# Value products of a self-attention in split fp32r, one step later in the loop

### What is the reference?

```python
def chunk_band_attention(q, k, v, rel_table):
    ...
    s = jnp.einsum('bnqhd,bnkhd->bhnqk', q, kb,
                   preferred_element_type=jnp.float32) * (LA_HD ** -0.5)
    ...
    s = jnp.where(valid[None, None, :, None, :], s + bias[None, :, None], NEG_INF)
    p = jax.nn.softmax(s, axis=-1).astype(v.dtype)
    o = jnp.einsum('bhnqk,bnkhd->bnqhd', p, vb)
    return o.reshape(b_, s_, LA_HEADS * LA_HD)
```

### What was edited?

The values are kept as a high and a low half in fp32r, side by side for each head (64 + 64 columns), as one stationary operand of 128 columns. The turned probabilities too are kept as two halves: ScalarE copies the high one, VectorE subtracts it to get the low one. The value products of a head become four matmuls with the high and four with the low probabilities, all in fp32r, into one PSUM bank, whose two halves of 64 partitions hold the products with the high and with the low values. ScalarE copies one half to SBUF (`out_copy`), VectorE adds the other (`out_sum`), ScalarE then copies the high half of the sum (`out_high`), and VectorE takes the low one from SBUF (`out_low`). A head's value products come one step later (n % 4 == 1), and the steps around them too. The loads of two constants move from GpSimd's queue to ScalarE's, and buffers are laid out anew.

```diff
 def values(h):                                             # TensorE
     bank = acc[:, h % 2, :]
-    pair = slice(2 * HDA * (h // 2), 2 * HDA * (h // 2 + 1))
+    if h == 0:
+        pe.wait_ge(freed_a.sem, freed_a.at(l, FREE_A["att_v"] + CH))
     pe.wait_ge(turned_out.sem, turned_out.at(l, CH * (h + 1)))
     if h >= 2:
-        pe.wait_ge(yc_lo.sem, yc_lo.at(l, h - 1))
+        pe.wait_ge(yc_sum.sem, yc_sum.at(l, h - 1))
+    both = [av[:, j, h, :, :].rearrange("p g d -> p (g d)") for j in range(CH)]
     for j in range(CH):
-        last = mm(bank[:, j * P:SEQ], av[:, j, pair], pt[:, j, j * P:SEQ],
-                  j == 0, j == CH - 1)
+        mm(bank[:, j * P:SEQ], both[j], pt_h[:, j, j * P:SEQ], j == 0, False)
+    pe.wait_ge(turned_low.sem, turned_low.at(l, CH * (h + 1)))
+    for j in range(CH):
+        last = mm(bank[:, j * P:SEQ], both[j], pt_l[:, j, j * P:SEQ], False, j == CH - 1)
     last.then_inc(att_out.sem, 1)
...
 def turn(n):
...
     if n >= 2:
-        pe.wait_ge(turned_out.sem, turned_out.at(l, n - 1))
+        pe.wait_ge(turned_low.sem, turned_low.at(l, n - 1))
...
-    if n and n % CH == 0:
+    if n > CH and n % CH == 1:
         values(n // CH - 1)
...
 def out_copy(h):                                           # ScalarE
     act.wait_ge(att_out.sem, att_out.at(l, h + 1))
+    if h >= 4:
+        act.wait_ge(yc_lo.sem, yc_lo.at(l, h - 3))
     r = head_rows(h)
-    fn(yc_h[r, h // 2, :], acc[r, h % 2, :], ACT.Copy).then_inc(yc_hi.sem, 1)
+    fn(yc_s[r, h // 2 % 2, :], acc[HDA:P, h % 2, :], ACT.Copy).then_inc(yc_part.sem, 1)
+
+def out_high(h):
+    act.wait_ge(yc_sum.sem, yc_sum.at(l, h + 1))
+    r = head_rows(h)
+    fn(yc_h[r, h // 2, :], yc_s[r, h // 2 % 2, :], ACT.Copy).then_inc(yc_hi.sem, 1)
...
+def turned_low_part(n):                                    # VectorE
+    h, i = divmod(n, CH)
+    dve.wait_ge(turned_out.sem, turned_out.at(l, n + 1))
+    low(pt_l[:, 0:i + 1, i * P:(i + 1) * P], tiles(aux[:, 2 + n % 2, :])[:, 0:i + 1, :],
+        pt_h[:, 0:i + 1, i * P:(i + 1) * P]).then_inc(turned_low.sem, 1)
+
+def out_sum(h):
+    dve.wait_ge(yc_part.sem, yc_part.at(l, h + 1))
+    y = yc_s[head_rows(h), h // 2 % 2, :]
+    tt_(y, y, acc[0:HDA, h % 2, :], ALU.add).then_inc(yc_sum.sem, 1)
+
 def out_low(h):
     dve.wait_ge(yc_hi.sem, yc_hi.at(l, h + 1))
     r = head_rows(h)
-    low(yc_l[r, h // 2, :], acc[r, h % 2, :], yc_h[r, h // 2, :]).then_inc(yc_lo.sem, 1)
+    low(yc_l[r, h // 2, :], yc_s[r, h // 2 % 2, :], yc_h[r, h // 2, :]).then_inc(yc_lo.sem, 1)
+
+def values_low(t):
+    dve.wait_ge(av_hi.sem, av_hi.at(l, t + 1))
+    low(av[:, t, :, 1, :], acc[:, t, :].rearrange("p (h d) -> p h d", h=HA),
+        av[:, t, :, 0, :]).then_inc(freed_a.sem, 1)
+
+values_low(2)
 for n in range(HA * CH):
...
     if n >= 1:
         normalise(n - 1)
+    if n >= 2:
+        turned_low_part(n - 2)
+    if n < 3:
+        values_low((3, 0, 1)[n])
     lru_beside(l, n)
-    if n > CH and n % CH == 2:
-        out_low(n // CH - 1)
+    if n > CH and n % CH == 3:
+        out_sum(n // CH - 1)
+    if n > 2 * CH and n % CH == 1:
+        out_low(n // CH - 2)
 normalise(HA * CH - 1)
+turned_low_part(HA * CH - 2)
+turned_low_part(HA * CH - 1)
+out_low(HA - 2)
+out_sum(HA - 1)
 out_low(HA - 1)
```

More of the change, by code:

```diff
@@ L418, in trunk @@
                 ak = sb("ak", [P, KB, SEQ], F32, att)
-                av = sb("av", [P, CH, BRW], F32, att)
+                sc = sb("sc", [P, CH, SEQ], F32, att)
                 gate_w = sb("gate_w", [P, 2, KB, P], F32, att)
[L421 to L424, removed]
+                av = sb("av", [P, CH, HA, 2, HDA], F32R, att)
+                pt_h = sb("pt_h", [P, CH, SEQ], F32R, att)
+                pt_l = sb("pt_l", [P, CH, SEQ], F32R, att)
+                yc_s = sb("yc_s", [P, 2, SEQ], F32, att)
                 neg_max = sb("neg_max", [P, HA * CH], F32, att)
@@ L470, in trunk @@
         bias = bias_back[:, :, ::-1]
-        row_f = pt[0:HN, 0, :]
+        row_f = sc[0:HN, 1, :]
         tt = tmp[3].rearrange("p (c m) -> p c m", c=CH)
@@ L525, in trunk @@
         exps, probs = Signal(sem("exps"), HA * CH), Signal(sem("probs"), HA * CH)
-        turned, turned_out = Signal(sem("turned"), HA * CH), Signal(sem("turned_out"), HA * CH)
+        turned, turned_out, turned_low = (Signal(sem(n), HA * CH) for n in ("turned", "turned_out", "turned_low"))
+        av_hi = Signal(sem("av_hi"), CH)
+        yc_part, yc_sum = Signal(sem("yc_part"), HA), Signal(sem("yc_sum"), HA)
         att_out = Signal(sem("att_out"), HA, start=1)
@@ L605, in _ @@
         def _(pool):
-            pool.dma_start(const[:, :], const_d).then_inc(const_loaded, 16)
-            pool.dma_start(mask_bits[:, :], masks_d).then_inc(const_loaded, 16)
             pool.memset(ones[:, :], 1.0).then_inc(consts_set, 1)
@@ L885, in attention @@
                 last.then_inc(rows_turned.sem, 1)
-                pe.wait_ge(freed_a.sem, freed_a.at(l, FREE_A["att_v"] + CH))
                 pe.wait_ge(q_padded.sem, q_padded.at(l, 2))
@@ L925, in lru_part @@
                     if part == 0:
+                        if j < 2:
+                            pe.wait_ge(freed_a.sem, freed_a.at(l, FREE_A["att_v"] + j + 1))
                         unit_here(l, UNIT0["lru_x"] + j)
@@ L945, in attention @@
                     else:
-                        pe.wait_ge(yc_lo.sem, yc_lo.at(l, HA - 1))
+                        pe.wait_ge(yc_sum.sem, yc_sum.at(l, HA - 1))
                         fill(l, 1)
@@ L1443, in attention @@
                     tile_ready(l, "att_v", t)
-                    fn(av[:, t, :], acc[:, t, :], ACT.Copy).then_inc(freed_a.sem, 1)
+                    fn(av[:, t, :, 0, :], acc[:, t, :].rearrange("p (h d) -> p h d", h=HA), ACT.Copy).then_inc(av_hi.sem, 1)
                 act.wait_ge(cols_ready.sem, cols_ready.at(l, 1))
@@ L1451, in turned_copy @@
                     act.wait_ge(att_out.sem, att_out.at(l, h))
-                    fn(pt[:, 0:i + 1, i * P:(i + 1) * P], tiles(aux[:, 2 + n % 2, :])[:, 0:i + 1, :],
+                    fn(pt_h[:, 0:i + 1, i * P:(i + 1) * P], tiles(aux[:, 2 + n % 2, :])[:, 0:i + 1, :],
                        ACT.Copy).then_inc(turned_out.sem, 1)
@@ L1466, in attention @@
                         turned_copy(n - 1)
-                    if n > CH and n % CH == 1:
+                    if n > CH and n % CH == 2:
                         out_copy(n // CH - 1)
+                    if n >= 2 * CH and n % CH == 0:
+                        out_high(n // CH - 2)
                     lru_beside(l, n)
                 turned_copy(HA * CH - 1)
+                out_high(HA - 2)
                 out_copy(HA - 1)
+                out_high(HA - 1)
                 for n in range(HA * CH, LRU_BESIDE_END):
@@ L1733, in _ @@
             act.sem_inc(freed_a.sem, 4)
+            act.dma_start(const[:, :], const_d).then_inc(const_loaded, 16)
+            act.dma_start(mask_bits[:, :], masks_d).then_inc(const_loaded, 16)
             for half in range(2):
@@ L2392 @@
     from concourse.bass_utils import run_bass_kernel_spmd
-    nc = bacc.Bacc("TRN2", target_bir_lowering=False, num_devices=1)
+    nc = bacc.Bacc("TRN2", target_bir_lowering=False, num_devices=1, dynamic_dma_scratch_size=1024)
     arrays = pack(**inputs)
```

### What did one profiled run look like?

The page is one execution under the profiler, slowest core; times in us unless marked ns, Lnnn a source line. Parts: engine busy times, 40 slices in busy tenths (PEclk is TensorE's granted clock), DMA queues, the critical chain, the costliest instruction groups (busy, mean ns, idle before and its releaser), DMA issues.

```text
span 3100.3 us, 41585 instructions
## 1 busy us (share of the span) xinstructions
PE 3025.0 (98%) x15344; PEld 2533.3 (82%) x15344; DVE 1495.9 (48%) x2284; ACT 717.2 (23%) x1445; POOL 1752.4 (57%) x992
## 2 busy tenths in 40 slices
PE   8999999999999999999999999999999999999998
PEld 7888886777888978888888888767778888788887
DVE  3332379666537235332243323786665471453313
ACT  1110124422222423110121102244222133231102
POOL 7666663543456745666656665635343558466664
PEclk9999999999999999999999999999999999999999
DMA  4222321211122312222222233212111224122231
GB/s 157 95 101 101 107 93 44 75 62 55 57 94 92 127 67 88 95 96 101 101 90 95 96 107 107 88 43 74 62 55 62 95 82 143 55 95 95 95 102 69
DMA packets 81089, 272.58 MB, mean 88 GB/s; under 512 B 8416, under 2 KB 16864, under 8 KB 80960
## 3 DMA queue, kind: packets, MB, share of 16 engines
q1 hardware_dynamic: 75808, 264.27, 24.6%
q10 hardware_dynamic: 5024, 5.92, 0.6%
q0 software_dynamic: 128, 0.56, 0.0%
HBM read 268.62 MB, written 2.10 MB: 87 GB/s over the span
## 4 chain that ended last, share of the span: by engine, by line
PE 91%; DVE 6%; issue 1%; ACT 1%; DMA 0%; SPq 0%; ACTq 0%; DVEq 0%
PE acc L652 81%; PE aux L652 8%; DVE dc L1940 1%; PE aux L907 0%; DVE lc L1940 0%; DVE xf L2049 0%; DVE xf L1857 0%; PE aux L1146 0%; DVE dc L2083 0%; DVE xl L1773 0%; DVE xf L1854 0%; DVE ml L1773 0%; DMA xf<-in_xT 0%; DVE gt L2045 0%; PE aux L1291 0%
## 5 line engine op out<-in xcount | busy, mean ns | idle before, releaser
L616 POOL TENSOR_TENSOR wl<-raw,wh 128x1024 fp32r<-128x1024 f32 x496 | 1216.7, 2454 | 80.9 <-ACT wh L1363 40.8
L619 POOL TENSOR_SCALAR wh<-raw 128x1024 fp32r<-128x1024 f32 x480 | 528.5, 1101 | 1232.2 <-PE acc L652 845.7
L652 PE MATMUL acc<-xh,wh 128*128 128x512 f32 (+1 forms) x2688 | 1028.4, 387 | 17.2 <-ACT xh L1363 14.5
L652 PE MATMUL acc<-xh,wl 128*128 128x512 f32 (+1 forms) x2688 | 990.5, 373 | 0.0
L652 PE MATMUL acc<-xl,wh 128*128 128x512 f32 (+1 forms) x2688 | 951.4, 373 | 0.0
L652 PEld LDWEIGHTS acc<-xh,wh 128*128 128x128 f32 x2688 | 516.2, 192 | 108.9 <-issue 22.7
L652 PEld LDWEIGHTS acc<-xh,wl 128*128 128x128 f32 x2688 | 516.6, 192 | 82.7 <-issue 5.7
L652 PEld LDWEIGHTS acc<-xl,wh 128*128 128x128 f32 x2688 | 489.5, 191 | 88.3
L1773 DVE TENSOR_TENSOR hl<-tmp,hh 128x512 f32 x88 | 237.9, 2704 | 81.6 <-ACT hh L1363 81.6
L652 PE MATMUL acc<-hh,wl 128*128 128x512 f32 (+1 forms) x704 | 264.6, 376 | 0.0
L652 PE MATMUL acc<-hl,wh 128*128 128x512 f32 (+1 forms) x704 | 264.6, 376 | 0.0
(11 more groups left out here) (300 smaller groups left out, 4022.7 us busy)
## 6 DMA issues: line engine op xcount, KB each, us to landing
raw<-in_stream SPq DMA_DIRECT2D x496, 512.0 KB, 3.2
xf<-in_xT SPq DMA_DIRECT2D x2, 1024.0 KB, 10.1
bias_back<-in_table ACTq DMA_DIRECT2D x2, 1024.0 KB, 8.3
mraw<-in_memT ACTq DMA_DIRECT2D x2, 1024.0 KB, 5.3
out_xT<-xf SPq DMA_DIRECT2D x16, 128.0 KB, 1.7
gate_w<-in_gate_w ACTq DMA_DIRECT2D x2, 512.0 KB, 5.3
sc<-in_ba_w ACTq DMA_DIRECT2D x2, 256.0 KB, 5.6
mask_bits<-in_masks POOLq DMA_DIRECT2D x1, 416.0 KB, 6.9
```

What stands on the lines that cost most here:

```text
L616: pool.tensor_tensor(wl[:, s, :], raw[:, s, :], wh[:, s, :].bitcast(F32), ALU.subtract).then_inc(unit_split, 1)
L619: pool.tensor_scalar(wh[:, s, :], raw[:, s, :], 1.0, 0.0, ALU.mult, ALU.add).then_inc(hi_step, 1)
L652: return pe.matmul(out, w, x, start=start, stop=stop, skip_group_check=True)
```

### What were the times without the change?

| | |
|---|---|
| median of 3 runs | 3099.35 us (3098.04 to 3099.75) |
| the profiled execution | 3102.16 us, span 3100.3 us |
| TensorE matmul (PE) busy | 3025.0 us, 98% |
| VectorE (DVE) busy | 1495.9 us, 48% |
| ScalarE (ACT) busy | 717.2 us, 23% |
| GpSimd (POOL) busy | 1752.4 us, 57% |
| chain that ended last | PE 91%, DVE 6%, issue 1%, ACT 1% |
| granted TensorE clock | 0.99 |

### Did it help?

The edit cost 0.75% of the run time.

The kernel after the change takes 3121.9 us (median of 6 runs, 3121.37 to 3127.43), against 3100.49 us for the kernel before in the same comparison: ratio 1.0075, 95% interval 1.0064 to 1.0085. The profiled execution, the longest of the six, took 3127.43 us, with a span of 3125.6 us.

A forecast was written before the change was run, and what follows sets the result against it. VectorE was taken to bound every head of the attention loop: 80.2 + 18.7 = 98.9 us busy, a loop of 102 to 103 against 91.6 us, 11 us more per layer, 22 in all; forecast 3121 us, range 3098 to 3136.

The forecast's parts named there:

- VectorE sets the pace already in two or three heads before the change: Attention loop before the change: VectorE busy 11.73 and 11.92 of 12.3 us there, 9.8 to 10 us deep in most others.
- VectorE would hold 80.2 + 18.7 = 98.9 us in the loop: Attention loop, one layer: VectorE's old plus added work, at 0.96 to 0.97 busy, makes 102 to 103 us against 91.6.
- The price of an eviction: VectorE in the attention loop: an eviction from PSUM with a subtraction takes 0.69 us for 512 columns, 64 or 128 partitions.
- the low halves of a head's probabilities: VectorE's added subtractions in the attention loop: 1,280 columns a head, 1.7 us, 13.7 us for eight heads.
- three low halves of the values: VectorE's added work inside the attention loop for the values' low halves: 2.1 us.
- 11 us more per layer, 22 in all, 3121 us: Attention loop, once per layer: VectorE's added work lengthens the kernel by 22 us; the moved constants add near nothing.
- TensorE saves 1.05 us a head: One head's value products: 2.2 us becomes about 1.15 us in two fp32r passes; 17 us in all where TensorE limits.
- TensorE's saving becomes waiting: Attention loop after the change: every head is bound by VectorE, so TensorE's 1.05 us a head turns into waiting.
- The way to the other side: Attention loop: new order avoids stalls in VectorE's 80 us, TensorE stays the limit, 17 us gained, 3082 us; faster overall 0.17.

### Why was the prediction right, and where it was not?

The main cause of the 21.4 us is VectorE's added work in the attention loop. The change takes time off TensorE, which is busy 98% of the whole span, and puts it on VectorE, busy 48% of the span, but in this loop VectorE was near full already. With the new work it is busy 99.3 of the loop's 104.3 us in layer 0, and a head takes 13.2 or 13.3 us, of which VectorE works 97%. Left without the low halves of the probabilities alone, the kernel took 3104.5 us, 17.4 us less than the whole change; with VectorE doing subtractions of the same shapes in their place that nothing waits for, it took 3130.8 us. VectorE's busy time in the loop of layer 0 was 88.4, 99.3 and 104.1 us in the three kernels (low halves left out, the whole change, the stand-in), and the loop took 95.2, 104.3 and 107.7 us. So the load sets the time, not the longer chain of semaphores.

Point by point:

- *VectorE sets the pace already in two or three heads before the change.* Right. The saving on TensorE alone, put into the kernel before, gave 4.9 us of the 13.4 us that its matmuls became shorter (3095.9 us); TensorE's waits for VectorE's normalisation grew with it, from 1.1 to 5.3 us in layer 0.
- *VectorE would hold 80.2 + 18.7 = 98.9 us in the loop and the loop take 102 to 103 us.* Nearly: 99.3 and 104.3 us. The price of an eviction, 0.69 us for 512 columns, came from rows of other evictions of the same kind; the new ones measured 0.68. The Trainium skill, "VectorE: DVE Perf Modes", section "The TRN2 errata", gives (N + 151)/0.96 ns for an fp32 two-tensor operation, 691 ns for 512 columns and, as an estimate, 291 for 128; the rows here, 684 and 286, agree within 2%, with one operand in PSUM too. That the sum came so close is in part luck. It priced the shorter subtractions by their columns, 1.7 us for the low halves of a head's probabilities, where they took 1.94 us, and counted three low halves of the values where four fell into the loop: some 2.5 us too little. What made up for most of it is that neighbouring VectorE records overlap (one begins at 487.44 us, the one ahead of it ends at 487.52): added up singly they grew by 22.6 us, VectorE's busy time by 19.1.
- *11 us more per layer, 22 in all, 3121 us.* Right: the first matmul behind the loop came 12.1 us later in layer 0, and 23.5 us later after both; the median is 3121.9 us.
- *TensorE saves 1.05 us a head.* Nearly: 0.84 us, from 2.93 us (scores and products in fp32) to 2.09 us.
- *TensorE's saving becomes waiting.* This step failed, though it did not move the forecast, which had not counted the saving. In the kernel after, going back to fp32 products cost 11 to 15 us more (3132.9 and 3134.7 us, 32.1 and 36.6 above the kernel before where the whole change is 21.4). TensorE has over 2 us to spare per head, but not at that place: ScalarE may copy the next head's first turned block only when the products are done, and VectorE needs that copy 0.47 us later. Products 0.84 us longer make VectorE, the engine that sets the pace, wait some 0.4 us in most heads, 3.4 us a layer, and the last head's longer products delay what follows the loop by their full 0.84 us; part of the cost stays unexplained. Spare time of an engine is not spare at each of its steps.
- *The way to the other side: VectorE's time holds stalls that the new order avoids, 3082 us.* It did not come. The stalls are there, and they stay: beside GpSimd's split of a weight unit the last convolution step takes 2.18 us in the loop before and 2.40 after the change, where its like takes 0.74. With the normalisation and a step of the gate arithmetic, which are stretched in the same way, an estimate from the lines by form gives 14.5 us of such stalls in the loop of layer 0 before and 15.3 after. So about 15 of the 99.3 us for which VectorE counts as busy are not work. With the low halves left out, the convolution step took 2.86 us, which is one reason why leaving out 15.5 us of VectorE's work a layer gave back 8.7.

The row for that convolution step in the loop before the change (count, busy us, mean ns):

```profile
L1940 DVE SCALAR_TENSOR_TENSOR lc<-xf,par,lc 128x509 f32<-128x509 f32 x4 | 8.7, 2180 | 0.0
```

What the remaining 8.6 us between 3095.9 us (saving alone) and 3104.5 us (all but the low halves) divide into, the sums of output halves, the low halves of the values or the shift by one step, was not taken apart; that VectorE is busy 88.4 of the loop's 95.2 us without the low halves, against 80.2 of 91.6 before the change, points to the same cause without showing it. Nor was the move of two constant loads to another queue tried alone.

### What carries over to other kernels?

Before work is moved from a busy engine to one with a low share, take the busy time of the receiving engine in the stage itself: 48% of the span was 88% of this loop, so that the added 19 us found 11 us of idle time, could use 6 of them, and made the loop 12.7 us longer. An engine's saving is worth what the step next on its chain waits for, not the sum of its shorter instructions; here 13.4 us of shorter matmuls gave 4.9 us in one setting, and undone in the other they cost 11 to 15. To tell load from dependency, replace the work by work of the same shapes that waits for nothing, and compare the engine's busy time before the total: here the stand-in turned out 4.7 us heavier a layer. And look into the busy time of the limiting engine: in the heads with the convolution one of its instructions, 2.40 us long instead of 0.74, was held up by another engine.

### What did the runs show of the hardware?

In these traces a VectorE operation with both inputs in SBUF is held up while GpSimd's subtraction runs; one that reads PSUM is not. Timeline of the kernel after:

```profile
496.48 2.59 POOL L616 TENSOR_TENSOR wl<-raw,wh 128x1024 fp32r<-128x1024 f32 x1
496.75 0.55 DVE L1790 TENSOR_TENSOR pt_l<-aux,pt_h 128x384 fp32r<-128x384 f32 x1
...
497.22 2.40 DVE L1985 SCALAR_TENSOR_TENSOR lc<-xf,par,lc 128x509 f32<-128x509 f32 x1
```

The subtraction from PSUM takes its usual 0.55 us beside GpSimd; the convolution step, 0.74 us elsewhere, ends 0.55 us after GpSimd does. The normalisation, with one input tensor in SBUF, can be held up too: for 128 columns it takes 2.27 us from 472.56 on, beside a GpSimd subtraction from 472.36 to 474.75, and 0.28 us at 487.24. The Trainium skill, "SBUF — State Buffer", section "SBUF: two separate sides", says that VectorE and GpSimd share a port pair as an exclusive lock for the whole instruction, and names VectorE operations with two SBUF inputs among those that take it; the rows agree.

The record of a matmul seems to begin before the array is free: behind the start of the same fp32 scores an fp32r matmul is recorded from 0.45 us on and an fp32 one from 0.86 us, and the first four fp32r products have 1.15 us on record where the next four have 0.81. The length of a group of matmuls is therefore better taken between two matmuls that are the same in both kernels.
